# Spare identity matmuls at three places of a decoder-layer kernel

**Trace summary.** The page is one execution under the profiler, slowest core; times in us unless marked ns, Lnnn a source line. Parts: engine busy times, 40 slices in busy tenths (PEclk is TensorE's granted clock), DMA queues, the critical chain, the costliest instruction groups (busy, mean ns, idle before and its releaser), DMA issues.

```text
span 1289.7 us, 15534 instructions
## 1 busy us (share of the span) xinstructions
PE 1226.0 (95%) x6160; PEld 601.5 (47%) x6160; DVE 397.4 (31%) x794; ACT 223.2 (17%) x459; POOL 72.3 (6%) x113
## 2 busy tenths in 40 slices
PE   5999999879799999999999999999999999999997
PEld 3777887766534334343433424242433434242433
DVE  2586774533420312212130321212130312212133
ACT  2234333412101011020201101020201111020202
POOL 5001103122200000000000000000000000000000
PEclk9999999879799999999999999999999999999999
DMA  9233110247499999999999999999999999999994
GB/s 272 87 112 104 33 66 1 88 166 244 156 401 425 430 428 428 428 429 427 430 428 429 428 428 428 428 428 429 428 429 428 428 428 428 429 427 429 428 429 166
DMA packets 49670, 434.16 MB, mean 337 GB/s; under 512 B 7166, under 2 KB 13642, under 8 KB 25068
## 3 DMA queue, kind: packets, MB, share of 16 engines
q1 hardware_dynamic: 48508, 430.11, 80.5%
q0 software_dynamic: 1136, 3.71, 1.1%
HBM read 428.91 MB, written 4.88 MB: 336 GB/s over the span
## 4 chain that ended last, share of the span: by engine, by line
PE 74%; DMA 18%; DVE 4%; ACT 1%; issue 1%; POOL 1%; DVEq 0%; SPq 0%; ACTq 0%; POOLq 0%
PE bank L885 27%; DMA ring<-in_w_up 18%; PE bank L904 12%; PE bank L867 7%; PE bank L913 5%; PE bank L536 4%; PE bank L484 3%; PE bank L628 3%; PE bank L818 3%; PE bank L875 2%; PE bank L648 1%; PE bank L685 1%; PE bank L694 1%; PE bank L707 1%; PE bank L692 1%
## 5 line engine op out<-in xcount | busy, mean ns | idle before, releaser
L885 PE MATMUL bank<-ring,xb 128*64 128x512 f32 x2048 | 452.1, 596 | 15.5 <-DMA ring<-in_w_up 15.5
L885 PEld LDWEIGHTS bank<-ring,xb 128*64 128x64 f32 x2048 | 142.8, 137 | 321.1 <-issue 288.6
L1384 DVE TENSOR_TENSOR qkv<-qkv,bank 128x512 f32<-128x512 f32 (+1 forms) x102 | 69.7, 683 | 540.6 <-PE bank L867 540.6
L904 PE MATMUL bank<-ring,zg 128*64 128x512 f32 x1024 | 226.8, 595 | 0.0
L904 PEld LDWEIGHTS bank<-ring,zg 128*64 128x64 f32 x1024 | 70.7, 137 | 131.8 <-issue 127.9
L913 PE MATMUL bank<-zg,ob 128*128 128x128 f32 x816 | 98.5, 278 | 0.0
L867 PE MATMUL bank<-xb,bT 128*128 128x512 f32 (+1 forms) x204 | 97.1, 611 | 1.4 <-ACT xb L1639 1.4
L913 PEld LDWEIGHTS bank<-zg,ob 128*128 128x128 f32 x816 | 95.6, 195 | 0.3 <-issue 0.3
L1368 DVE TENSOR_SCALAR xb<-bank 128x512 f32<-128x512 f32 x32 | 33.4, 1044 | 175.0 <-PE bank L484 175.0
L536 PE MATMUL bank<-hT,ring 128*128 128x288 f32 x320 | 81.0, 414 | 0.0
L1628 ACT ACTIVATE zg<-xb 128x512 f32<-128x512 f32 x32 | 20.2, 632 | 339.5 <-DVE xb L1368 339.5
(11 more groups left out here) (346 smaller groups left out, 882.1 us busy)
## 6 DMA issues: line engine op xcount, KB each, us to landing
ring<-in_w_up SPq DMA_DIRECT2D x128, 2048.0 KB, 21.9
ring<-in_w_down SPq DMA_DIRECT2D x64, 2048.0 KB, 21.5
ring<-in_w_in SPq DMA_DIRECT2D x7, 2048.0 KB, 8.6
ring<-in_w_out SPq DMA_DIRECT2D x2, 2048.0 KB, 7.8
ring<-in_state_gdn SPq DMA_DIRECT2D x4, 512.0 KB, 9.8
out<-ring POOLq DMA_DIRECT2D x1, 2048.0 KB, 12.0
xb<-in_x_prompt SPq DMA_DIRECT2D x1, 1024.0 KB, 5.3
sls<-in_state_gla SPq DMA_DIRECT2D x4, 256.0 KB, 7.0
```

The lines of the kernel that those rows point to most:

```text
L885: last = pe.matmul(bank[2 * q + g][CAP * h:CAP * (h + 1), :], xeT[:, k, q * CAP:(q + 1) * CAP], w[:, kk, g, h, :], start=False, stop=k == ...
L904: last = pe.matmul(bank[5][CAP * h:CAP * (h + 1), :], aT[:, k, CAP * u:CAP * (u + 1)], w[:, k, h, :], start=u == 0 and k == 0, stop=u == 1 ...
L1384: v.tensor_tensor(d, d, bank[banks[at]][0:TN[t], :], ALU.add).then_inc(sems["sc_ok"], 1)
```

**Timings so far.**

| | before |
|---|---|
| median of three runs | 1294.22 us |
| the profiled execution's own time | 1291.41 us |
| span of the profiled execution | 1289.7 us |
| TensorE matmul busy | 1226.0 us (95%) |
| DMA from 400 to 1250 us | 428 GB/s |
| mean granted TensorE clock over the span | 0.982 |
| granted clock 256 to 260, 260 to 264, 268 to 272, 272 to 276 us | 0.52, 0.50, 0.50, 0.84 |
| granted clock 328 to 332, 336 to 340, 340 to 344, 344 to 348 us | 0.50, 0.50, 0.81, 1.00 |

**Task.**

```python
h = rmsnorm(x, rms_mix_w)
proj = h @ w_in                       # q, k, v, z, a, b of the delta heads; q, k, v, g, lr of the GLA heads
o_gdn = gated_rmsnorm(gated_delta_rule(conv(q, k, v), g, beta, state_gdn), gdn_norm_w, z)   # 4 heads, chunks
o_gla = gated_rmsnorm(gla_chunked(q, k, v, gk, state_gla), gla_norm_w, g)                   # 4 heads, chunks
x = x + concat(o_gdn, o_gla) @ w_out
xn = rmsnorm(x, rms_ffn_w)
logits = xn @ w_router + b_router     # 32 experts, top 4, softmax over the four
x = x + sum over the four of gate_e * (swiglu(xn @ w_up[e] + b_up[e]) @ w_down[e] + b_down[e])
y = rmsnorm(x, rms_final_w)
```

**Change tried.** A helper multiplies the 128 x 128 identity by itself, a given number of times, into a PSUM bank that nobody reads afterwards before it is overwritten. It is called with 14 matmuls ahead of the wait for the normalized input, with 5, 13 and 7 ahead of the waits for the three tiles of the mixer's output rows (preceded by a wait until bank 1 has been read), and with 15 ahead of the wait for the routing.

```diff
             c.tick(turn(bank[7][:, 0:60], vrow[:], 60), "p_vec")
+
+            def keep_busy(b, times):
+
+                for _ in range(times):
+                    pe.matmul(bank[b][:, 0:P], ident[:], ident[:], start=True, stop=True)
+
+            keep_busy(6, 14)
             pe.wait_ge(sems["h_ok"], 3)
...
             heads(bank[6], lambda h: Att[2][:, h, :], lambda h: nr(2, h), "p_smp", SMP)
 
-            for t in range(NTT):
-                n = TN[t]
+            pe.wait_ge(sems["ch_ok"], 5)
+            for t in range(NTT):
+                n = TN[t]
+                keep_busy(1, (5, 13, 7)[t])
                 pe.wait_ge(sems["o_ok"], t + 1)
...
             c.tick(i, "p_lg")
             state_update(4)
+            keep_busy(7, 15)
 
             pe.wait_ge(sems["route_ok"], 1)
```

**Estimate beforehand.** It took the chain to be bound by the tensor engine, waiting for other engines, then working at half clock. Start 4.5, mixer rows 2.7 and positions 2.5 made 9.7 us, 9 kept: 1285.2 us, range 1280.5 to 1292.5.

**After the run.** New time over old: 0.9928, so faster.

| | before | after |
|---|---|---|
| median, 13 runs of each | 1297.95 us | 1285.3 us |
| lowest to highest | 1289.98 to 1299.92 us | 1282.43 to 1293.05 us |
| profiled execution's own time | 1291.41 us | 1285.31 us |
| its span | 1289.7 us | 1283.6 us |
| TensorE matmul busy | 1226.0 us | 1235.1 us |

The ratio after to before is 0.9928 with a 95% interval of 0.9908 to 0.9948: the change takes 0.72%, about 9.3 us, off the time, and the interval reaches from 6.7 to 11.9 us. The two medians differ by 12.65 us, more than that, as the runs of the kernel before spread over 10 us; the size of the gain is known to a few us only. The tensor engine is busy for longer and the kernel ends earlier.

The account below looks back on a forecast made before the run.

Parts of the forecast that it names:

- The start: First us of the kernel: 128x288 records and transposes run faster after spare work; 4.5 us less, overrun already taken off.
- The mixer rows: Mixer output rows: first part of the output projection falls from 6.28 to 3.9 us, transposes mostly hidden; 2.7 us.
- The positions: Ahead of the expert loop: state update gives 1.7 us, short matmuls before it 1 us, gather limited; 2.5 us.
- the gather: Matmuls at the positions, claimed to wait for VectorE too, which held the positions' gain to 2.5 us.
- The end moves with the loop's start: Expert loop: weights stream at 428 GB/s, requested as slots are used, so an earlier start moves the whole stream forward.
- The sum: All three places, all on the chain: 9.7 us together, of which 9 us were kept.
- The other side: All three places: remaining gaps drop the clock, spare matmuls overrun by 0.8, 2.2, 2.8 us; about 1300 us; slower 0.07.

**Why the prediction came out right, and which terms missed.**

The cause of the gain is the tensor engine's clock. In the kernel before, the work behind the engine's waits at the three places ran at half clock, and spare work in the wait had the clock full when the needed work came, at the start (257 ns a record against 419) and ahead of the positions. The same 32 matmul records behind the positions took 3.68 us before and 1.96 us after, at granted clocks of 0.50 and 0.98; with that fill alone they took 1.96 us again, and with either of the other fills alone 3.68 us.

**The start, forecast 4.5 us: right in size.** The 24 transposes fell from 6.95 to 4.42 us (4.5 forecast; VectorE's eight evacuations of them took 4.39 us without a gap, where before it waited 0.34 us ahead of seven of the eight and 0.84 us ahead of the first) and the 16 records of 128x288 behind them from 6.71 to 4.11 us (3.9 forecast); the first full projection began at 23.68 us in place of 28.73 us. Across six profiles, three with the fill at the start and three without, the difference is 4.6 us. The timed runs bear it out in part: with this fill alone the spans are 3 to 6 us shorter than those of the kernel before at the same mean granted clock, but by the medians the time fell by 2.4 us only (0 to 7.5 by the interval), so that some of the gain may have gone to drops of the clock elsewhere. One term missed: the forecast took off 0.8 us for spare work at half clock that overruns the wait, and no overrun came, as the 28 spare records took 6.25 us, not 6.9, and ended 0.20 us ahead of the input. That the start was at half clock can't be read from its clock, which is recorded as 1.00 in both kernels. It is read from the records, 419 ns each before, 257 ns after (4.11 us over 16), with much the same DMA share over them, 1.21 and 1.19, so that transfers don't explain the difference. Records overlap; from its own start to its own end such a record took 687 ns in the median before and 406 ns after, and in the kernel before a 128x288 record of L818 took 687 ns in the median from 269 to 273 us, where the clock is recorded as 0.50, and 406 ns from 274 to 282 us, at 1.00 again. So the recorded 1.00 doesn't tell how fast the start ran.

**The mixer rows, forecast 2.7 us: the term that was mis-sized.** The step took it that with the fill the clock is full when the output projection begins, so that its first 16 records fall from 6.28 to 3.9 us. It was in one traced execution, with this fill alone, where they took 4.15 us. With all three fills the clock fell twice in that stretch, the second time as the projection began, and the 16 records took 5.83 us; with transposes as spare work they took 5.66 us. Without spare work at this place they took 6.28, 5.56 and 5.61 us, so two of the three filled executions show no more than two unfilled ones. Over six profiles, three with this fill and three without, the part is worth 0.8 us on average, between nothing and 2.3 us, which rests on one execution of each kind; the time with this fill alone (1292.41 us beside 1294.5, ratio 0.9949 to 1.0004) doesn't settle it further.

**The positions, forecast 2.5 us: right in kind, somewhat small.** It is worth 3.2 us. The state update gave its 1.7 us and the short matmuls before it 1.1 us. The term that was too small is the gather, which the forecast held back by VectorE: in the kernel after it did wait 0.47 us for VectorE, but its 48 records still fell from 7.51 to 5.62 us. The gather, first in the kernel before, then in the kernel after:

```profile
337.52 7.51 PE L913 MATMUL bank<-zg,ob 128*128 128x128 f32 x48
```

```profile
333.09 5.62 PE L923 MATMUL bank<-zg,ob 128*128 128x128 f32 x48 [0.47 <-DVE zg L1409]
```

One step missed here: the forecast had the 15 spare matmuls take 3.7 us at full clock, inside the wait. They took 5.25 us, since the clock fell to 0.50 while they ran, from 325 to 328 us, and overran the wait by 0.46 us. The clock was at 1.00 again from 329 us, when the needed work came, which paid for that.

**The end moves with the loop's start: right.** From the expert loop's first scatter matmul to the end it is 925.55 us before and 925.41 us after: the earlier start of the loop moved the whole stream of weights, as forecast.

**The sum.** 9.7 us were added up and 9 kept; the stages give 4.6 + 0.8 + 3.2 = 8.6 us, and the timed runs 9.3 us (0.52% to 0.92% of 1297.95 us). The sum stayed close because the positions' 0.7 us above their forecast made up a part of the 1.9 us that the mixer rows fell short. The forecast end, 1285.2 us, stands beside a measured 1285.3 us, but that closeness is partly luck: it was reckoned from 1294.22 us, and the kernel before had medians of 1297.95 and 1294.5 us in later sets of runs. One profiled pair would have misled: it gives 6.1 us, as 5.05 + 0.66 + 3.33 us of gain in the three stages and 0.14 us in the loop met a loss of 3.08 us between 24 and 237 us, where the change adds nothing and where the clock drops at other times in every execution.

**The other side** was a time of 1300 us, with remaining gaps that drop the clock and spare matmuls that overrun at half clock. The clock did drop, but the overrun was 0.46 us at the positions and nothing at the start, and ahead of the second mixer tile 1.18 us of the wait were left.

**What to carry to other kernels.**

Where the tensor engine waits for other engines on the path that sets the end, price the work behind the wait at both clocks (here the same 32 records took 3.68 us at 0.50 and 1.96 us at 1.00); if it ran at half, fill the wait with spare work into a bank nobody reads, up to the moment when the needed work comes. It doesn't always pay: at the mixer rows the clock fell again as the needed work began, to 0.50 from 267 to 270 us. Judge each place by its own stretch in several profiles: a stretch that nothing touched differed here by 9.2 us between executions, as much as the three fills gain together. Transposes of the identity served here as well as matmuls: ratios of 0.9925 and 0.9928.

**What the runs showed of the hardware.**

- The clock also fell while the engine was busy throughout, as the profile counts it: in the kernel before it was busy for all 62 us from 170 to 232 us, with the clock at 1.00 up to 224 us and at 0.50 from 226 to 232 us; in the kernel after it was busy for 4.00 of 4.00 us from 324 to 328 us, with spare work, at a mean granted clock of 0.59. So both drops came without an idle wait right before, and the second came in spite of a fill.
- The runs' spread follows the clock. Of the 26 runs of the kernel before, six with a mean granted clock of 0.974 have spans of 1298.0 to 1298.4 us and four with 0.980 have 1290.3 to 1291.2 us.
- Before its change the kernel's own runs lie between 1288.04 and 1300.8 us (26 runs). In six profiles the stretch with drops to 0.50 between 95 and 107 us and between 205 and 243 us is where the spans differ most, apart from the changed places.
- Filling the waits with transposes of the identity in place of matmuls gave the same ratio, 0.9925 (0.9892 to 0.9958) beside 0.9928 (0.9908 to 0.9948).
- In the kernel before the granted clock is recorded as 1.00 from 22 to 45 us, but a record of 128x288 takes 419 ns on average in the 16 from 22.19 us and 245 ns in the 64 from 28.73 us.
